# Sliding-window values: value columns as weights, two head pairs in one go, gates transposed ahead of the product

## The edit

Two pairs are handled in one go (four goes). The value matmuls have the roles turned: 64 columns of `av` are the weights, placed in column half `e` of the array (output partitions 64e to 64e+63), and the transposed probabilities of 128 queries are the moving data, so the output comes already transposed. GpSimd multiplies the gates of four heads by the reciprocals of their denominators into `y`; TensorE transposes this product right behind the values; ScalarE copies it to `yaT`; VectorE multiplies it by the values; ScalarE makes the high part from that and GpSimd the low part. The diff, with the declarations of the four new semaphores and of nothing else left out:

```diff
--- before.py
+++ after.py
@@ -81,8 +81,11 @@
 PAIRS = AH // 2
 A_L_AT = [T_3B + 1 + 2 * j for j in range(PAIRS)]
 A_T_AT = [T_3B + 3 + 2 * j for j in range(PAIRS - 1)] + [T_MK + 2]
-A_V_AT = [T_3B + 4 + 2 * j for j in range(PAIRS - 2)] + [T_MK + 1, T_MK + 5]
-A_Y_AT = [T_3B + 5 + 2 * j for j in range(PAIRS - 2)] + [T_MK + 3, T_MK + 7]
+GOES = PAIRS // 2
+A_G_AT = [T_3B + 4 + 4 * g for g in range(GOES - 1)] + [T_MK + 1]
+A_V_AT = [T_3B + 6 + 4 * g for g in range(GOES - 1)] + [T_MK + 4]
+A_P_AT = [t + 1 for t in A_V_AT]
+A_Y_AT = [t + 2 for t in A_V_AT]
 B_L_AT = [T_MK + 2 + 6 * h for h in range(BH)]
 B_T_AT = [[t + 3, t + 4] for t in B_L_AT]
 B_V_AT = [t + 6 for t in B_L_AT]
@@ -450,6 +457,7 @@
         W = at("W", [P, SEQ], F32, X + 4 * KB)
         aq = at("aq", [P, 1024], F32, X)
         bcq = at("bcq", [P, 2, 512], F32, X + 8 * KB)
+        yaT = at("yaT", [P, 2 * P], F32, X + 8 * KB)
         gsc = at("gsc", [P, 2 * 1024], F32, X + 12 * KB)
         av = at("av", [P, 2, P], F32, X + 20 * KB)
         kzT = at("kzT", [P, 2, 2, P], F32, X + 26 * KB)
@@ -613,6 +621,22 @@
             for n in range(TICKS):
                 if n + NW - 1 < TICKS and by_pool(n + NW - 1):
                     low(n + NW - 1)
+                for g in range(GOES):
+                    if n == A_G_AT[g]:
+
+                        heads = slice(4 * g, 4 * g + 4)
+                        if g == 0:
+                            pool.wait_ge(s.own_evac, 3)
+                        else:
+                            pool.wait_ge(s.g_turned, g)
+                        pool.wait_ge(s.a_rec, g + 1)
+                        shares = rec[:, heads].rearrange("p (c o) -> p c o", o=1).to_broadcast([P, 4, CHUNK])
+                        pool.tensor_tensor(chunks(y[:, :, :].rearrange("p a b -> p (a b)"), 4), chunks(gsc[:, 2 * P * g:2 * P * g + 2 * P], 4),
+                                           shares, ALU.mult).then_inc(s.g_made, 1)
+                    if n == A_Y_AT[g]:
+                        pool.wait_ge(s.y_high, 2 * g + 2)
+                        parts = [t[0][:, 2 * g:2 * g + 2, :].rearrange("p a b -> p (a b)") for t in (yT_lo, yT_hi)]
+                        pool.tensor_tensor(parts[0], yaT[:, :], parts[1].bitcast(F32), ALU.subtract).then_inc(s.y_low, 2)
                 if n == T_IK:
 
                     pool.wait_ge(s.rb_copied, 3)
@@ -668,7 +692,9 @@
                 act.activation(sq_junk[:, :], xn_raw[:, :], ACT.Square, accum_out=ssq[:, i:i + 1]).then_inc(s.sq_done, 1)
 
             def y_high(m):
-                act.wait_ge(s.y_turned, m + 1)
+                act.wait_ge(s.y_turned, m - PAIRS + 1)
+                if m == PAIRS:
+                    act.wait_ge(s.y_low, PAIRS)
                 act.activation(yT_hi[m // 8][:, m % 8, :], bank[7][:, 256 + P * (m % 2):256 + P * (m % 2) + P], ACT.Copy)\
                    .then_inc(s.y_high, 1)
 
@@ -721,9 +747,6 @@
                     query_high(0)
                     query_high(1)
                     own_gate(3)
-                for j in range(PAIRS):
-                    if n == A_Y_AT[j]:
-                        y_high(j)
                 for h in range(BH):
                     if n == B_Y_AT[h]:
                         y_high(8 + h)
@@ -851,6 +874,23 @@
                     act.wait_ge(s.a_logits, PAIRS // 4)
                     act.wait_ge(s.bqT_ready, 1)
                     act.activation(bqT_hi, bqT[:, :, :].rearrange("p a b -> p (a b)"), ACT.Copy).then_inc(s.bq_high, 1)
+                for j in range(PAIRS):
+                    if n == A_T_AT[j]:
+                        act.wait_ge(s.a_turned, j + 1)
+                        if j >= 2:
+                            act.wait_ge(s.a_out, j // 2)
+                        act.activation(PT[:, j % 2, :], bank[6], ACT.Copy).then_inc(s.a_copied, 1)
+                for g in range(GOES):
+                    if n == A_V_AT[g]:
+
+                        act.wait_ge(s.g_turned, g + 1)
+                        if g >= 1:
+                            act.wait_ge(s.y_low, 2 * g)
+                        act.activation(yaT[:, :], bank[7][:, 256:512], ACT.Copy).then_inc(s.g_copied, 1)
+                    if n == A_Y_AT[g]:
+                        act.wait_ge(s.ya_made, g + 1)
+                        act.activation(yT_hi[0][:, 2 * g:2 * g + 2, :].rearrange("p a b -> p (a b)"), yaT[:, :], ACT.Copy)\
+                           .then_inc(s.y_high, 2)
                 if MEM_AT <= n < MEM_AT + 4:
                     c = n - MEM_AT
                     act.wait_ge(s.memT_loaded, 64)
@@ -861,12 +901,6 @@
                     if n == C_Y_AT[c]:
                         y_high(12 + 2 * c)
                         y_high(13 + 2 * c)
-                for j in range(PAIRS):
-                    if n == A_T_AT[j]:
-                        act.wait_ge(s.a_turned, j + 1)
-                        if j >= 2:
-                            act.wait_ge(s.a_out, j - 1)
-                        act.activation(PT[:, j % 2, :], bank[6], ACT.Copy).then_inc(s.a_copied, 1)
                 for h in range(BH):
                     if n == B_T_AT[h][0]:
                         act.wait_ge(s.b_turned, 2 * h + 1)
@@ -876,7 +910,7 @@
                 for c in range(2):
                     if n == C_T_AT[c]:
                         act.wait_ge(s.c_turned, c + 1)
-                        act.wait_ge(s.a_out, PAIRS)
+                        act.wait_ge(s.a_out, GOES)
                         act.activation(PT[:, c, :], bank[6], ACT.Copy).then_inc(s.c_copied, 1)
                 for j in range(PAIRS):
                     if n == A_L_AT[j]:
@@ -1123,8 +1157,10 @@
                     ins.then_inc(s.y_done, 1)
 
             def y_free(m):
-                if m >= 2:
-                    dve.wait_ge(s.y_turned, m - 1)
+                if m < PAIRS + 2:
+                    dve.wait_ge(s.g_turned, GOES)
+                else:
+                    dve.wait_ge(s.y_turned, m - PAIRS - 1)
 
             def residual(i):
 
@@ -1150,9 +1186,11 @@
                         dve.wait_ge(s.sel_done, 2)
                         dve.wait_ge(s.tb_loaded, 16 * SHIFTS)
                     dve.tensor_tensor(TB[:, h, :], TB[:, h, :], W[:, :], ALU.add).then_inc(s.tbm_ready, 1)
-                for j in range(PAIRS):
-                    if n == A_Y_AT[j]:
-                        y_low(j, j + 1)
+                for g in range(GOES):
+                    if n == A_P_AT[g]:
+                        dve.wait_ge(s.g_copied, g + 1)
+                        dve.wait_ge(s.a_out, g + 1)
+                        dve.tensor_tensor(yaT[:, :], bank[7][:, 0:2 * P], yaT[:, :], ALU.mult).then_inc(s.ya_made, 1)
                 for h in range(BH):
                     if n == B_Y_AT[h]:
                         y_low(8 + h, 9 + h)
@@ -1188,19 +1226,12 @@
                     if n == C_Y_AT[c]:
                         y_low(12 + 2 * c, 14 + 2 * c)
                         y_low(13 + 2 * c, 14 + 2 * c)
-                for j in range(PAIRS):
-                    if n == A_V_AT[j]:
-                        dve.wait_ge(s.a_probs, j + 1)
-                        dve.reciprocal(rec[:, 2 * j:2 * j + 2], den[:, 2 * j:2 * j + 2]).then_inc(s.a_rec, 1)
-                        y_free(j)
-                        if j == 0:
-                            dve.wait_ge(s.own_evac, 3)
-                        dve.wait_ge(s.a_out, j + 1)
-                        dve.wait_ge(s.a_rec, j + 1)
-                        carry()
-                        for e in range(2):
-                            cols = slice(CHUNK * e, CHUNK * e + CHUNK)
-                            gated(j, cols, bank[7][:, cols], 2 * j + e, e == 1)
+                for g in range(GOES):
+                    if n == A_G_AT[g]:
+
+                        heads = slice(4 * g, 4 * g + 4)
+                        dve.wait_ge(s.a_probs, 2 * g + 2)
+                        dve.reciprocal(rec[:, heads], den[:, heads]).then_inc(s.a_rec, 1)
                 for h in range(BH):
                     if n == B_V_AT[h]:
                         i = AH + h
@@ -1487,7 +1518,7 @@
                 last.then_inc(done, 1)
 
             def y_turn(m, count=1):
-                pe.wait_ge(s.y_done, m + count)
+                pe.wait_ge(s.y_done, m - PAIRS + count)
                 for i in range(m, m + count):
                     last = pe.transpose(bank[7][:, 256 + P * (i % 2):384 + P * (i % 2)], y[:, i % 2, :], ident[:, :])
                 last.then_inc(s.y_turned, count)
@@ -1501,32 +1532,37 @@
                 if n == BQ_AT:
                     pe.wait_ge(s.aqT_low, 2)
                     turn(bank[7], [bcq[:, 0, P * i:P * i + P] for i in range(4)], s.q_turned)
-                for j in range(PAIRS):
-                    if n == A_Y_AT[j]:
-                        y_turn(j)
                 for h in range(BH):
                     if n == B_Y_AT[h]:
                         y_turn(8 + h)
                 for c in range(2):
```

(30 more changed lines are left out.)

## What the kernel has to compute

```python
hn = rms_norm(h, g_norm)
proj = hn @ w_in
(aq, ak, av, bq, bk, bv, iq, ik, iw, cq, gate) = split(proj)
# A: query chunk c (64 rows) reads chunks c-2..c, with a sink in the softmax
logits = einsum('bcqgrd,bckgd->bcgrqk', qc, kb) * 64**-0.5 + bias
m = maximum(max(logits, axis=-1, keepdims=True), sink)
p = exp(logits - m)
probs = p / (sum(p, axis=-1, keepdims=True) + exp(sink - m))
oa = einsum('bcgrqk,bckgd->bcqgrd', probs, vb)
# B: indexer, top-256 keys, attention on them; C: attention into 256 memory tokens
y = concatenate([oa, ob, oc], axis=-1) * silu(gate)
h = h + y @ w_out
out = rms_norm(h, g_final)
```

## The kernel as it stood

| | |
|---|---|
| time, median of 3 runs | 471.96 us (470.42 to 495.57) |
| the profiled execution | 454.06 us, span 452.3 us |
| granted TensorE clock of its cores | 0.992 to 0.996 |
| PE (TensorE matmul) busy | 438.7 us, 97% |
| DVE (VectorE) busy | 338.9 us, 75% |
| ACT (ScalarE) busy | 271.8 us, 60% |
| POOL (GpSimd) busy | 86.3 us, 19% |
| chain that ended last | PE 78%, DMA 7%, DVE 7%, ACT 3% |
| 285 to 295 us: busy PE / DVE / ACT | 9.62 / 4.59 / 4.58 us |
| 295 to 305 us | 10.00 / 7.07 / 5.69 us |
| 305 to 315 us | 8.84 / 6.11 / 6.78 us |
| 315 to 325 us | 10.00 / 9.52 / 9.07 us |

### One profiled run, no edit

One profiled execution on the slowest core, in us unless ns is written; L12 is line 12 of the kernel. 1 busy time (PEld: TensorE's weight loads), 2 busy tenths in 40 slices (PEclk: granted clock), 3 DMA queues, 4 the chain that ended last, 5 costly groups with the idle time before them and its releaser, 6 DMA issues.

```text
span 452.3 us, 6341 instructions; the slowest of 8 cores (448.5 to 452.3 us)
## 1 busy us (share of the span) xinstructions
PE 438.7 (97%) x2258; PEld 370.7 (82%) x2258; DVE 338.9 (75%) x647; ACT 271.8 (60%) x412; POOL 86.3 (19%) x43
## 2 busy tenths in 40 slices
PE   6999999999999999999999999998999999999993
PEld 6888888888898888888888887787899988888872
DVE  2497756355289999999999987466977575588894
ACT  3657738345177666666676676557763544677882
POOL 0000000004304655566556521000000000000000
PEclk9899999999999999999999999999999999999998
DMA  6577864524068899999899867867069436999912
GB/s 152 164 245 233 247 164 150 188 74 136 13 191 274 276 319 325 320 270 298 274 290 325 270 185 182 224 172 237 0 203 295 134 93 188 297 343 342 338 73 93
DMA packets 36780, 97.24 MB, mean 215 GB/s; under 512 B 4556, under 2 KB 7372, under 8 KB 36748
## 3 DMA queue, kind: packets, MB, share of 16 engines
q1 hardware_dynamic: 32780, 89.88, 63.2%
q10 hardware_dynamic: 3968, 6.95, 6.0%
HBM read 94.97 MB, written 1.58 MB: 213 GB/s over the span
## 4 chain that ended last, share of the span: by engine, by line
PE 78%; DMA 7%; DVE 7%; ACT 3%; issue 3%; SPq 1%; POOL 1%; ACTq 0%; DVEq 0%; POOLq 0%
PE bank L1335 21%; PE bank L1337 20%; PE bank L1339 20%; DVE w_lo L965 4%; DMA w_raw<-w_stream 4%; PE bank L1395 3%; ACT w_hi L650 2%; PE bank L1486 2%; PE bank L1441 2%; PE bank L1442 2%; PE bank L1443 2%; PE bank L1534 2%; DMA w_raw_own<-w_stream 2%; DMA x_gained<-x_turned 2%; PE bank L1522 1%
## 5 line engine op out<-in xcount | busy, mean ns | idle before, releaser
L650 ACT ACTIVATE w_hi<-w_raw 128x512 fp32r<-128x512 f32 (+2 forms) x124 | 101.0, 821 | 58.7 <-PE bank L1339 31.1
L965 DVE TENSOR_TENSOR w_lo<-w_raw,w_hi 128x512 fp32r<-128x512 f32 (+2 forms) x102 | 91.5, 909 | 35.7 <-ACT w_hi L650 35.6
L1335 PE MATMUL bank<-w_hi,hn_hi 128*128 128x512 f32 (+2 forms) x304 | 104.9, 379 | 0.1
L1337 PE MATMUL bank<-w_lo,hn_hi 128*128 128x512 f32 (+2 forms) x304 | 102.9, 373 | 0.0
L1339 PE MATMUL bank<-w_hi,hn_lo 128*128 128x512 f32 (+2 forms) x304 | 102.9, 373 | 0.0
L1335 PEld LDWEIGHTS bank<-w_hi,hn_hi 128*128 128x128 f32 x304 | 57.1, 188 | 10.7 <-DVE w_lo L965 0.5
L1339 PEld LDWEIGHTS bank<-w_hi,hn_lo 128*128 128x128 f32 x304 | 57.1, 188 | 10.2
L1337 PEld LDWEIGHTS bank<-w_lo,hn_hi 128*128 128x128 f32 x304 | 57.2, 188 | 9.6
L610 POOL TENSOR_TENSOR w_lo<-w_raw,w_hi 128x1024 fp32r<-128x1024 f32 (+1 forms) x22 | 52.0, 2362 | 63.8 <-DVE w_lo L965 33.0
L1335 PE MATMUL bank<-hn_hi,w_hi 128*128 128x512 f32 x124 | 40.1, 396 | 2.9 <-DVE hn_lo L944 2.9
L1337 PE MATMUL bank<-hn_lo,w_hi 128*128 128x512 f32 x124 | 39.8, 394 | 0.0
(11 more groups left out here) (216 smaller groups left out, 736.4 us busy)
## 6 DMA issues: line engine op xcount, KB each, us to landing
w_raw<-w_stream SPq DMA_DIRECT2D x57, 512.0 KB, 6.0
w_raw<-w_stream SPq DMA_DIRECT2D x64, 256.0 KB, 4.9
x_gained<-x_turned SPq DMA_DIRECT2D x15, 512.0 KB, 7.2
w_raw_own<-w_stream SPq DMA_DIRECT2D x14, 512.0 KB, 5.7
w_raw_out<-w_stream SPq DMA_DIRECT2D x12, 512.0 KB, 7.4
w_raw_early<-w_stream SPq DMA_DIRECT2D x9, 512.0 KB, 6.9
w_raw_early<-w_stream SPq DMA_DIRECT2D x16, 256.0 KB, 5.7
w_raw_idx<-w_stream SPq DMA_DIRECT2D x5, 512.0 KB, 5.3
```

The lines of the kernel that those rows point to most:

```text
L650: act.activation(w_hi[:, n % NW, 0:w], raw, ACT.Copy).then_inc(s.w_high, 1)
L965: dve.tensor_tensor(dst, raw, hi.bitcast(F32), ALU.subtract).then_inc(s.w_low_dve, 1)
L1335: pe.matmul(d, hi, r, start=start, stop=False, skip_group_check=mixed)
L1337: pe.matmul(d, hi, r, start=False, stop=False, skip_group_check=mixed)
```

## Measured

Faster: a run takes 0.87% less time than it did.

The changed kernel takes 450.54 us (median of 11 runs). The kernel before, over 11 runs, has a median of 456.19 us. The ratio is 0.9913, with a 95% interval of 0.9896 to 0.9931, so the kernel became 0.9% faster, 3 to 5 us. Run again on another chip the change gave 451.15 us against 453.94 us, ratio 0.9934 (0.9913 to 0.9955). The ratio and its interval leave out the executions of 469 us and more (five of the eleven before, one of the eleven after), a slower state of the chip; the medians keep them.

What follows compares the result with a forecast made beforehand. TensorE was taken to set the time, busy 439 of the 452 us span. From 472.0 us, minus 3.2 for values, minus 0.5 for fewer stops, plus 0.3 for a GpSimd wait, gave 468.6 us, range 463 to 474 us.

Steps and rivals of the forecast that it cites:

- The level it subtracted from: Whole kernel: 472.0 us taken as the starting time from which the TensorE savings are subtracted.
- Column halves overlap: Sliding heads' value matmuls on TensorE: 64-column weights on alternating array halves overlap, values fall from 6.5 to about 3.3 us.
- Wider moving data alone should cost nothing.: Value matmuls: moving 128 columns instead of 64 costs nothing, from sparse values at 7.9 against 8.2 us for 64 records.
- Half as many stops, 0.5 us off.: TensorE's waits for turned probabilities and gated values, 1.6 us before: half as many stops save 0.5 us.
- 0.3 us for a new wait on GpSimd.: TensorE, waiting on GpSimd's new work: 0.3 us added back; GpSimd's eight 256-column operations put at about 0.6 us each.
- off TensorE's path: VectorE loses roughly 8 us of small work; its work and GpSimd's leave TensorE unaffected, with two ticks (5 us) of slack.
- The rival, 476 us: Column halves do not overlap and the GpSimd-TensorE-ScalarE-VectorE chain stops TensorE about 1 us in each of four goes; no separate chance.

## Looking back

### Why the prediction was wrong, though the change it forecast was near

The main cause of the measured 0.9% is on TensorE. On the full array the value records of a float32 matmul started one by one, 0.112 us apart; with 64 value columns as weights, placed on alternating column halves of the array, they start two at a time and pair follows pair after 0.109 us. Taking two head pairs in one go pays the edges of such a group four times instead of eight. The values fell from 6.7 to 4.1 us, and the stretch that holds the change, from the first query transpose to the first memory logits, from 112.0 to 108.7 us. Neither part does this alone: with only the turned values the stretch took 111.6 us, with only the new schedule 110.9 us.

- **The level it subtracted from.** The prediction was 472.0 - 3.2 - 0.5 + 0.3 = 468.6 us, with 463 to 474 us as its range; measured were 450.5 us. The step that failed is the 472.0. It was the median of three executions between 470 and 496 us, and the same table had a profiled execution of the same kernel at 454.06 us. Over 11 executions the kernel before has a median of 456.2 us, on another chip 453.9 us. From 454.06 the same sum gives 450.7. The forecast change, -3.4 us or a ratio of 0.993, lies inside the interval of the measured ratio (0.9896 to 0.9931) at its upper end. Three executions of which the nearest lies 16 us above the profiled one say that the level is not known, and the range should have reached down to it.
- **"Column halves overlap": value matmuls from 6.5 to 3.3 us.** The saving was 2.5 us and not 3.2. The traces bear the overlap out inside a group: two records within 0.007 us, then the next two 0.109 us later, against one every 0.112 us on the full array, which is a doubled pace. What the sum lacked are the ends of a group. Eight records took 0.59 us and sixteen 1.02 us, so eight more cost 0.43 us and 0.16 us are paid once a group. The halves are not named in the records. With four records in a row issued to the same half the pairs stayed and the second of each started 0.014 us behind instead of 0.007, which fits two halves that each work off their own queue; with that order a go took 1.07 instead of 1.02 us. A kernel on one half alone was not run, so the overlap is read from the traces and not isolated by an experiment.
- **"Wider moving data alone should cost nothing."** True on the full array, where records are 0.112 us apart with 64 moving columns and with 128, so something other than the moving columns sets that pace. The Trainium skill's page "TensorE: Matmul & The Clock Gate", section "LDWEIGHTS (loading the stationary operand)", has loading time go with the number of weight columns; its figure of P/1.2 ns gives an estimate of 107 ns for 128 columns, and the trace's 0.112 us is near it. On the column halves the statement is false: with 64 moving columns instead of 128 the pairs were 0.058 us apart instead of 0.109. For 64 weight columns the same figure of the Trainium skill's page gives an estimate of 53 ns, and the trace's 0.058 us is near that; no run tells there whether the load or the 64 moving columns set the pace. The wider moving data cost nothing against the old form only because 0.109 us is still under 0.112.
- **Half as many stops, 0.5 us off.** The direction was right. Of the 1.6 us of waits that it started from, 1.2 us stood only on the slowest core, behind a weight tile that landed late; the six quiet cores had 0.4 us. What the sum lacked is that a group on half-width tiles costs 0.09 us more ahead of it (0.32 instead of 0.23 us) and about 0.16 us once inside. Those edges nearly eat the gain when eight groups pay them (0.4 us left), which makes the two-pair schedule a condition of the gain and not an extra. The Trainium skill's page "TensorEngine Tiling (Array Packing)", section "Key Properties", says that a change of tiling mode drains TensorE; the trace agrees, since with full-width values in the same schedule the 0.09 us disappeared.
- **0.3 us for a new wait on GpSimd.** There was none. Its operations took 1.0 us and not the 0.6 us that a quarter of the 1024-column time suggested, but TensorE never waited for them. A wait of 0.3 to 0.5 us for ScalarE's softmax output came instead on seven cores (0.9 us on the eighth).
- **VectorE "off TensorE's path".** Mostly, not wholly. Its busy time fell by 2.0 us (338.9 to 336.9), not the 8 us of work that were counted off, as it also took on four products of 0.42 us. With the gate product and the low part back on VectorE the stretch grew by 0.6 to 0.9 us. Behind a weight tile that lands late (ScalarE waits up to 4.0 us for it, on six cores of the changed kernel and on two before) VectorE works nearly without a gap, and on four cores TensorE waits for an eviction there, 1.2 us on the slowest. That gives a little back of what TensorE gained.
- **The rival, 476 us**, needed halves without any gain and a stop of 1 us a go. The values did speed up and the stops did not come.

### What to carry to other kernels

When one operand of a small float32 matmul has 64 columns and the other 128, make the narrow one the weights, place neighbours on the two column halves, and compare the spacing of starts in the timeline, not the duration of a record. Look at single starts as well: an average over a group hid here that records start in pairs. Gather such matmuls into few, long groups, since entering and leaving the half-width shape was paid per group here and took most of the gain with groups of eight. Before subtracting anything, check the level: where the profiled execution and the timed runs differ by more than the effect, predict the ratio and let the range hold both levels.

### What the hardware showed beyond that

- Records of a float32 value product inside a group: on the full array one every 0.112 us, with 64 or 128 moving columns; on alternating column halves two every 0.109 us with 128 moving columns, and two every 0.058 us with 64.
- Changing to half-width tiles costs 0.09 us ahead of the group. Issuing four records in a row for one half instead of two leaves the pairs in place and makes a go of 16 records 5% longer (1.07 us for 1.02).
- One chip granted a mean clock of 0.90 to all kernels over the whole span, yet 1.00 on most cores inside this stretch, and 0.87 on one of them in the 191 us ahead of it. Its stretches can be compared with those of other chips where the clock in them was 1.00, its times can't.
- A two-input float32 operation of 256 columns took 0.42 us on VectorE and 0.98 to 1.07 us on GpSimd, more than a quarter of GpSimd's 2.40 us for 1024.
